# A transformer kernel whose inputs are laid out by the host: one array of weight units, and GpSimd's loads moved forward

## The chip, the cores and the metric

The kernel runs on one core of one Trainium2 chip. The metric is the device time of one execution in microseconds (us), the lower the better.

## The reference, cut to what matters

The input is 256 tokens of width 1024, and a memory of 256 rows of width 1024. Two blocks follow each other, all in float32:

- first block: a gated feed-forward network (FFN, `h + 0.5 * (silu(n @ gate) * (n @ up)) @ down`, inner width 2816, `n` the RMS-normed `h`), a mixer (one projection `w_in` to 5120 columns, 8 heads of stick-breaking attention and 8 of block attention with partial rotary, two sigmoid gates with a bias, and an output projection), and a second FFN;
- second block, two layers: a mixer (even: gated spatial mixing with the 4 x 128 x 128 weights `e_w_s`, and forgetting attention; odd: pooling and a short convolution), cross attention to the normed memory, and an FFN of inner width 2816.

The RMS norm divides by `sqrt(mean(x*x) + 1e-6)` per token and multiplies by a gain per column. Nothing in the change alters what is computed. Layouts made from the inputs by the host (transposes, reorderings) are inputs of the kernel afterwards.

## The kernel before, in words

TensorE multiplies with the activations as stationary tiles (128 x 128, transposed so that the contracted column is on the partitions) and the weights as moving tiles (128 x 512). Each float32 factor is split into a high part (float32r) and a low rest, and each product is made of three matmuls (high x high, high x low, low x high; lines 1897 to 1899, in `products`).

**Units.** All weights are read in one order, `STREAM`, cut into 404 units of 128 x 1024 floats (512 KB). A unit is loaded by SyncE into one of the raw buffers (`raws`: 6 slots in the FFNs, 3 elsewhere), ScalarE copies it into `wh` (the high part, line 712), VectorE subtracts to get `wl` (line 1261), and TensorE multiplies: 2 weight rows of tiles x 2 token tiles x 3 matmuls = 12 matmuls of 512 columns a unit. `split(u)` works four units ahead (`LEAD`). The semaphores `loaded`, `high_done`, `low_done` and `units_used` tie the four engines. Each engine's program is written out in its own order: there is no planner. Each of the four FFNs has 66 units; most of it is a loop whose pass `c` has four gate/up units and two down units. In that loop the hidden activation is transposed by a DMA transpose that ScalarE issues (line 795), rejoined by VectorE (line 1337), and split again (lines 712 and 1343).

**Loads.** SyncE loads each unit by two DMAs of 256 KB: gate and up halves with rows of 1 KB (line 475), down halves and squares with rows of 2 KB (lines 481 and 455). The first unit is loaded in four pieces of 128 KB (line 511).

**Layouts made on the chip.** `x` is loaded in three pieces with tokens on the partitions. For the first norm TensorE transposes it (`xt_first`, line 1955: 16 transposes), ScalarE and VectorE multiply by the gain and split it into `aTh` and `aTl`. The gains arrive as rows: 8 for the first norm, transposed at once (line 2080), and all others through `vrows`, loaded by 13 small DMAs of GpSimd (line 611) and transposed late in the first FFN (line 2089). The memory is transposed by TensorE at the end of the second FFN (16 transposes, `memory_transposes`, line 1955). `e_w_s` is transposed by TensorE (`spatial_weights`, line 2104) between the second and third unit of the first mixer's `w_in`.

**GpSimd's order (around the change).** GpSimd makes `rstd` from the sums of squares (lines 588 and 589), computes the rotary angles, then waits for `cos_arg` at line 636 (ScalarE makes |angle| at line 881, after the first FFN), computes `turn_p` (line 637), and only then issues, each behind a wait for a unit of the first FFN: the gate bias (line 642), `tri` and `causal` (646, 647), `strict` (650) and `e_w_s` (651). Then it makes the `rstd` of the mixer's norm. VectorE's first act in the mixer is to wait for that `rstd` and for the three constant tables, and then it splits units 70 to 73.

Of the kernel before, what the change touches and what calls it, by code (L numbers as in the profile page):

```python
# [45 lines left out]
WARM_UP = (6, 2)  # L46
# [93 lines left out]
def two_block_kernel(nc, d, out):  # L140
    ctx = ExitStack()
    with ctx:
# [82 lines left out]
        gain_rows = scores[0:KT, 0, 0:P]  # L225
# [26 lines left out]
        def kview(ap):  # L252
            return ap.rearrange("(k p) n -> p k n", p=P)

        ffn_w = [tuple(kview(d[n][l]) for n in names) for names, l in (
            (("ffn1_w_gate", "ffn1_w_up", "ffn1_w_down"), 0),
            (("ffn2_w_gate", "ffn2_w_up", "ffn2_w_down"), 0),
            (("w_gate_2", "w_up_2", "w_down_2"), 0),
            (("w_gate_2", "w_up_2", "w_down_2"), 1))]
# [18 lines left out]
        x_loaded = [sem(f"x_loaded{i}") for i in range(3)]  # L278
# [31 lines left out]
        vecs_ready = sem("vecs_ready")  # L310
# [9 lines left out]
        ws_psum = sem("ws_psum")  # L320
        ws_copied = sem("ws_copied")
# [39 lines left out]
        mt_psum = sem("mt_psum")  # L361
        mt_evac = [sem("mt_evac_a"), sem("mt_evac_d")]
# [48 lines left out]
        MEM_BANKS = [7, 0, 1, 6]  # L411
# [20 lines left out]
        def _(sp):  # L432
# [18 lines left out]
            def load_square(u, w, k0, n0):  # L451

                free_raw(u)
                for j in range(2):
                    sp.dma_start(raws[SLOT[u]][:, 512 * j:512 * j + 512],
                                 w[:, k0 + j, n0:n0 + 512]).then_inc(loaded[SLOT[u]], 16)

            def load_chunk(u, w, n0, kts=KT):
                for i in range(kts // 2):
                    load_square(u + i, w, 2 * i, n0)  # L460

            def load_quarters(u, w):

                for i, (kq, h) in enumerate(QUARTERS):
                    free_raw(u + i)
                    for j in range(2):
                        dst = raws[SLOT[u + i]][:, 512 * j:512 * j + 512].rearrange("p (k n) -> p k n", k=2)
                        k0 = 4 * kq + 2 * j
                        sp.dma_start(dst, w[:, k0:k0 + 2, 256 * h:256 * h + 256]).then_inc(loaded[SLOT[u + i]], 16)
# [8 lines left out]
            def load_down(u, f, k, c=0):  # L478
                free_raw(u, c)
                for j in range(2):  # L480
                    sp.dma_start(raws[SLOT[u]][:, 512 * j:512 * j + 512],
                                 ffn_w[f][2][:, bass.ds(k, 1), 512 * j:512 * j + 512])\
                      .then_inc(loaded[SLOT[u]], 16)

            def load_ffn(f):
                u = FIRST[f"ffn{f}"]
                for i in range(4):
                    if f == 0 and i == 0:
                        load_first_unit()
                    else:  # L490
                        load_gate_up(u + i, f, i, 0)
                    if f == 0 and i == 1:

                        sp.dma_start(x[:, :, 512:D], xv[:, :, 512:D]).then_inc(x_loaded[2], 16)
                def load_pass(c):
                    for i in range(4):
                        load_gate_up(u + 4 + i, f, i, c + 1, c)
                    for k in range(2):
                        load_down(u + 8 + k, f, 2 * c + k, c)

                load_pass(0)
                with sp.Fori(1, NFC - 1, 1) as c:
                    load_pass(c)
                for k in range(2):
                    load_down(u + 64 + k, f, 2 * (NFC - 1) + k)

            def load_first_unit():

                for k in range(2):
                    for g in range(2):  # L510
                        sp.dma_start(raw[:, 0, 512 * k + FC * g:512 * k + FC * g + FC], ffn_w[0][g][:, k, 0:FC])\
                          .then_inc(first_loaded if k == 0 else loaded[0], 16)

            sp.dma_start(x[:, :, 0:T], xv[:, :, 0:T]).then_inc(x_loaded[0], 16)
            load_ffn(0)
            w_in, w_sb, w_mo = kview(d["w_in"][0]), kview(d["w_branch_sb"][0]), kview(d["w_branch_moba"][0])
            w_o = kview(d["w_out"][0])
            for m, n0 in enumerate(W_IN_COLS):
                load_chunk(FIRST["w_in"] + 4 * m, w_in, n0)
            for n in range(2):  # L520
                load_chunk(FIRST["branch_sb"] + 2 * n, w_sb, 512 * n, 4)
            for i, (n, g) in enumerate(OUT_MOBA):
                load_square(FIRST["branch_moba"] + i, w_mo, 2 * g, 512 * n)
            for i, (n, g) in enumerate(OUT_8):
                load_square(FIRST["w_out"] + i, w_o, 2 * g, 512 * n)
            load_ffn(1)
            e_in, e_out = kview(d["e_w_in_2"][0]), kview(d["e_w_out_2"][0])
            wkv = [kview(d["xa_wkv_2"][l]) for l in range(2)]
            wq = [kview(d["xa_wq_2"][l]) for l in range(2)]
            wo = [kview(d["xa_wo_2"][l]) for l in range(2)]  # L530
            load_chunk(FIRST["mem_k0"], wkv[0], 0)
            load_chunk(FIRST["mem_v0"], wkv[0], 512)
            for m, n0 in enumerate(E_IN_COLS):
                load_chunk(FIRST["e_in"] + 4 * m, e_in, n0)
            load_chunk(FIRST["mem_k1"], wkv[1], 0)
            load_chunk(FIRST["mem_v1"], wkv[1], 512)
            for i, (n, g) in enumerate(OUT_8):
                load_square(FIRST["e_out"] + i, e_out, 2 * g, 512 * n)
# [2052 lines left out]
```

## Time and profile before

| | us |
|---|---|
| median of 3 runs (lowest, highest) | 1230.85 (1230.56, 1231.96) |
| the profiled execution | 1230.22 |
| its span | 1228.4 |
| TensorE busy | 1210.2 |
| VectorE busy | 777.2 |
| ScalarE busy | 686.9 |
| GpSimd busy | 76.1 |
| mean DMA rate over the span | 186 GB/s |

The profile is of one execution. Busy time of TensorE counts from a matmul's start to its modelled end, which overlaps the next one, so a busy TensorE is not one at its peak: what counts is the step from one matmul's start to the next. Engines in the rows: PE is TensorE (PEld its weight load), DVE VectorE, ACT ScalarE, POOL GpSimd, SP SyncE; a "q" behind the name is the engine's issuing side. `L1897` is line 1897 of the kernel.

### The profile page before, as it was taken

The page shows a single profiled execution, that of the slowest core. Times are in us where ns is not written, and L with a number is a line of the kernel's source. Part 1 is how long each engine was busy: PE and PEld are TensorE (multiplying, and loading weights), DVE is VectorE, ACT ScalarE, POOL GpSimd, SP SyncE. Part 2 cuts the span into 40 slices and gives each one's busy share as a digit, 9 for nine tenths or more (in the row PEclk, how much of TensorE's full clock was granted, in tenths as well). Part 3 has the DMA queues.
Part 4 walks back from the last instruction along what each step waited for, and adds up shares of the span by engine and source line. Part 5 has one row for each costly group of instructions (what it writes and reads, how often), then busy time and mean ns, then how long its engine had stood idle before and what let it go on. Part 6 is the DMA issues. An engine that isn't in the chain of part 4 may idle for free.

```text
span 1228.4 us, 17228 instructions
## 1 busy us (share of the span) xinstructions
PE 1210.2 (99%) x5716; PEld 997.6 (81%) x5716; DVE 777.2 (63%) x1089; ACT 686.9 (56%) x1011; POOL 76.1 (6%) x129
## 2 busy tenths in 40 slices
PE   9999996999999999999999999999999999999998
PEld 7888885877788888888888788888888888888887
DVE  5655554498775655656777767655566666755554
ACT  6555553476555644556666666645455447655543
POOL 0540001000000000000220110000000001000000
PEclk9999998999999999999999999999999999999999
DMA  8976754544446877764655436867754543777771
GB/s 276 257 211 201 202 154 148 180 151 151 143 159 219 240 239 228 218 171 133 198 167 172 138 103 206 236 205 218 222 171 138 188 155 121 220 218 211 222 220 45
DMA packets 204994, 228.88 MB, mean 186 GB/s; under 512 B 51808, under 2 KB 146768, under 8 KB 204944
## 3 DMA queue, kind: packets, MB, share of 16 engines
q1 hardware_dynamic: 164608, 213.70, 55.7%
q10 hardware_dynamic: 38448, 9.77, 4.0%
q0 software_dynamic: 1888, 4.75, 1.4%
q8 instruction: 30, 0.49, 0.2%
q14 instruction: 20, 0.16, 0.0%
HBM read 217.68 MB, written 1.05 MB: 178 GB/s over the span
## 4 chain that ended last, share of the span: by engine, by line
PE 97%; ACT 1%; DVE 1%; DMA 0%; POOL 0%; issue 0%; ACTq 0%; POOLq 0%
PE bank L1897 30%; PE bank L1899 30%; PE bank L1898 30%; PE bank L1955 2%; PE bank L2153 1%; PE bank L2169 1%; PE bank L2140 1%; PE bank L2138 0%; DMA sb_probs<-e_w_s 0%; ACT sb_probs L1180 0%; PE bank L1993 0%; PE bank L2490 0%; PE bank L2074 0%; DVE sb_rmax L1792 0%; PE bank L2479 0%; PE bank L2171 0%
## 5 line engine op out<-in xcount | busy, mean ns | idle before, releaser
L1897 PE MATMUL bank<-sb_wh,sb_aTh 128*128 128x512 f32 (+1 forms) x1132 | 440.3, 389 | 0.0
L1899 PE MATMUL bank<-sb_wh,sb_aTl 128*128 128x512 f32 (+1 forms) x1132 | 434.5, 384 | 0.0
L1898 PE MATMUL bank<-sb_wl,sb_aTh 128*128 128x512 f32 (+1 forms) x1132 | 434.3, 384 | 0.0
L1261 DVE TENSOR_TENSOR sb_wl<-sb_raw,sb_wh 128x1024 fp32r<-128x1024 f32 x271 | 328.0, 1222 | 107.0 <-ACT sb_wh L712 95.9
L712 ACT ACTIVATE sb_wh<-sb_raw 128x1024 fp32r<-128x1024 f32 (+1 forms) x273 | 285.5, 1054 | 115.3 <-PE bank L1899 48.6
L1899 PEld LDWEIGHTS bank<-sb_wh,sb_aTl 128*128 128x128 f32 x1132 | 213.0, 188 | 42.5
L1897 PEld LDWEIGHTS bank<-sb_wh,sb_aTh 128*128 128x128 f32 x1132 | 213.1, 188 | 41.6 <-issue 1.0
L1898 PEld LDWEIGHTS bank<-sb_wl,sb_aTh 128*128 128x128 f32 x1132 | 213.2, 188 | 40.1
L1261 DVE TENSOR_TENSOR sb_wl<-sb_z,sb_wh 128x1024 fp32r<-128x1024 f32 x132 | 158.9, 1222 | 38.7 <-ACT sb_wh L712 38.7
L712 ACT ACTIVATE sb_wh<-sb_z 128x1024 fp32r<-128x1024 f32 x132 | 137.3, 1058 | 65.6 <-PE bank L1899 45.6
L774 ACT ACTIVATE sb_junk<-bank,sb_rstd 128x256 f32<-128x256 f32 x88 | 37.0, 472 | 166.2 <-PE bank L1899 166.2
L1897 PE MATMUL bank<-sb_wh,sb_hTh 128*128 128x512 f32 x320 | 124.9, 390 | 0.0
L1899 PE MATMUL bank<-sb_wh,sb_hTl 128*128 128x512 f32 x320 | 124.5, 389 | 0.0
L1898 PE MATMUL bank<-sb_wl,sb_hTh 128*128 128x512 f32 x320 | 124.5, 389 | 0.0
L1324 DVE SCALAR_TENSOR_TENSOR sb_scores<-bank,sb_rstd,sb_junk 128x256 f32<-128x256 f32 x88 | 38.6, 480 | 128.7 <-ACT sb_junk L774 128.7
L1897 PE MATMUL bank<-sb_wh,sb_yTh 128*128 128x512 f32 x192 | 77.6, 404 | 0.0
L1899 PE MATMUL bank<-sb_wh,sb_yTl 128*128 128x512 f32 x192 | 75.1, 391 | 0.0
L1898 PE MATMUL bank<-sb_wl,sb_yTh 128*128 128x512 f32 x192 | 74.9, 390 | 0.0
L1899 PEld LDWEIGHTS bank<-sb_wh,sb_hTl 128*128 128x128 f32 x320 | 60.1, 188 | 12.5
L1897 PEld LDWEIGHTS bank<-sb_wh,sb_hTh 128*128 128x128 f32 x320 | 60.1, 188 | 12.4
L1898 PEld LDWEIGHTS bank<-sb_wl,sb_hTh 128*128 128x128 f32 x320 | 60.1, 188 | 12.3
L712 ACT ACTIVATE sb_aTh<-bank,sb_vecs 128x256 fp32r<-128x256 f32 x72 | 28.4, 475 | 39.4 <-PE bank L1955 39.4
(241 smaller groups left out, 929.0 us busy)
## 6 DMA issues: line engine op xcount, KB each, us to landing
sb_raw<-w_in SPq DMA_DIRECT2D x80, 256.0 KB, 3.0
sb_z<-ffn_w_down SPq DMA_DIRECT2D x64, 256.0 KB, 4.0
sb_z<-w_down SPq DMA_DIRECT2D x64, 256.0 KB, 3.9
sb_raw<-w_gate SPq DMA_DIRECT2D x54, 256.0 KB, 3.3
sb_raw<-w_up SPq DMA_DIRECT2D x54, 256.0 KB, 4.1
sb_raw<-ffn_w_gate SPq DMA_DIRECT2D x53, 256.0 KB, 3.7
sb_raw<-ffn_w_up SPq DMA_DIRECT2D x53, 256.0 KB, 4.3
sb_raw<-e_w_in SPq DMA_DIRECT2D x40, 256.0 KB, 3.0
```

The source lines that it names most:

```text
L712: return act.activation(dst, src, ACT.Copy, scale=scale)
L774: act.activation(silu[:, t, :], bank[first_bank + t][:, 0:FC], ACT.Silu, scale=rs(norm, t))\
L1261: dve.tensor_tensor(wl[:, u % NSPLIT, :], raws[SLOT[u]], wh[:, u % NSPLIT, :].bitcast(F32), ALU.subtract).then_inc(low_done, 1)
L1324: dve.scalar_tensor_tensor(hid[:, t, :], bank[first_bank + t][:, FC:2 * FC], rs(norm, t), silu[:, t, :], ALU.mult, ALU.mult).then_inc(h_re ...
L1897: pe.matmul(dst, lh, w_hi, start=start, stop=False)
L1898: pe.matmul(dst, lh, w_lo, start=False, stop=False)
L1899: return pe.matmul(dst, ll, w_hi, start=False, stop=stop)
L1955: ins = pe.transpose(dst[:, T * j + P * t:T * j + P * t + P], tiles(j, t), ident[:])
L2140: pe.matmul(bank[4 + i % 2][:, P:3 * P], q[:, P:T], k[:, 0:T], start=True, stop=True).then_inc(at.s_psum, 1)
L2153: ins = pe.transpose(bank[6][:, tok(j)], probs[:, i % 4, tok(j)], ident[:])
L2169: pe.matmul(bank[7][r, a:a + T], v[:, 0, c], pT[:, 0:T], start=True, stop=False)
```

## The change

The host now packs inputs before the launch. All weights are one array `h_units` [404, 128, 1024] in reading order, so a unit is one contiguous block whose partition rows are 4 KB, and SyncE loads it by one DMA. `h_xT` and `h_memT` are `x` and the memory with columns on the partitions; `h_vecs` [128, 114] holds all gains and small vectors as columns; `h_wsT` is `e_w_s` transposed; `h_wf` are the eight forget-gate columns.

On the chip:

- TensorE no longer transposes `x` for the first norm, the gains, `vrows`, `e_w_s` or the memory. Its warm-up is 11 matmuls on zeros in one run (before: 6, the first transposes, 2).
- For the first norm, ScalarE and VectorE split `xT` from SBUF, one 128 x 256 tile at a time. The squares are made from `xT` (two ScalarE operations of 128 x 1024), added up by GpSimd (four additions), then TensorE sums over the partitions by four matmuls with 8 columns (`sum_squares`, after the fourth unit), and VectorE copies the sums out.
- `x` itself, needed only at the end of the first FFN, is loaded behind unit 9. `ident` is loaded behind unit 3.
- The memory is loaded twice: as before, for its squares, and transposed (1 MB more) by four GpSimd loads in the second FFN.
- GpSimd's wait for `cos_arg` and the operation behind it are moved behind the loads of the bias, the tables and `e_w_s`.

The core of the diff:

```diff
-WARM_UP = (6, 2)
+WARM_UP = 11
...
-            def load_gate_up(u, f, i, chunk, c=0):
+            def load_unit(u, c=0):
                 free_raw(u, c)
-                dst = raws[SLOT[u]].rearrange("p (k g n) -> p g k n", k=2, g=2)
-                for g in range(2):
-                    sp.dma_start(dst[:, g], ffn_w[f][g][:, 2 * i:2 * i + 2, bass.ds(FC * chunk, FC)])\
-                      .then_inc(loaded[SLOT[u]], 16)
+                at = u if isinstance(c, int) and c == 0 else u + 6 * c
+                sp.dma_start(raws[SLOT[u]].unsqueeze(1), units[bass.ds(at, 1)].rearrange("u p n -> p u n"))\
+                    .then_inc(loaded[SLOT[u]], 16)
...
+                    if f == 0 and i == 0:
+                        sp.dma_start(xT[:, 2:4, :], d["h_xT"][:, 2:4, :]).then_inc(xt_in[1], 16)
                     if f == 0 and i == 1:
-                        sp.dma_start(x[:, :, 512:D], xv[:, :, 512:D]).then_inc(x_loaded[2], 16)
+                        sp.dma_start(xT[:, 4:KT, :], d["h_xT"][:, 4:KT, :]).then_inc(xt_in[2], 16)
...
                 load_pass(0)
+                if f == 0:
+                    for t in range(NT):
+                        sp.dma_start(x[:, t, :], xv[:, t, :]).then_inc(x_in, 16)
...
+            for h in range(2):
+                a = h * KT * T // 2
+                pool.wait_ge(xsq_done, h + 1)
+                link(pool.tensor_tensor(xsq[:, a:a + 2 * T], xsq[:, a:a + 2 * T], xsq[:, a + 2 * T:a + 4 * T], ALU.add))
+                pool.tensor_tensor(xsq[:, a:a + T], xsq[:, a:a + T], xsq[:, a + T:a + 2 * T], ALU.add).then_inc(xsq_added, 1)
             token_rstd(0, 0)
...
-            pool.wait_ge(cos_arg, 1)
-            pool.tensor_scalar(turn_p[:], turn_p[:], -1.0, float(np.pi / 2), ALU.mult, ALU.add).then_inc(cos_arg, 1)
-
             bg = d["b_gate"]
...
             pool.wait_ge(units_used, 60)
             pool.dma_start(strict[:], d["c_strict"]).then_inc(consts_in, 16)
-            pool.dma_start(ws_raw, d["e_w_s_2"][0].rearrange("g t s -> t g s")).then_inc(ws_in, 16)
+            pool.dma_start(wsT[:, :, :], d["h_wsT"]).then_inc(ws_in, 16)
+
+            pool.wait_ge(cos_arg, 1)
+            pool.tensor_scalar(turn_p[:], turn_p[:], -1.0, float(np.pi / 2), ALU.mult, ALU.add).then_inc(cos_arg, 1)
+
             token_rstd(1, 1)
...
-            act.dma_start(ident[:], d["c_ident"]).then_inc(ident_in, 16)
-            act.dma_start(gain_rows, d["ffn1_norm"][0].rearrange("(k p) -> k p", p=P)).then_inc(gain_in, 16)
-            act.dma_start(x[:, :, T:512], xv[:, :, T:512]).then_inc(x_loaded[1], 16)
+            act.dma_start(xT[:, 0:2, :], d["h_xT"][:, 0:2, :]).then_inc(xt_in[0], 16)
+            act.dma_start(vecs[:], d["h_vecs"]).then_inc(vecs_in, 16)
...
+            act.wait_ge(vecs_in, 16)
+            act.wait_ge(xt_in[0], 16)
+            first_xt_high(0, 1)
+            act.wait_ge(first_loaded, 16)
             copy(wh[:, 0, 0:512], raw[:, 0, 0:512]).then_inc(first_high, 1)
+            first_xt_high(1, 2)
+            act.wait_ge(loaded[0], 16)
             copy(wh[:, 0, 512:UNIT], raw[:, 0, 512:UNIT]).then_inc(high_done, 1)
+            act.wait_ge(xt_in[1], 16)
+            first_xt_high(2, 4)
+            split(1 - LEAD)
+            act.wait_ge(xt_in[2], 16)
+            first_xt_high(4, KT)
+            split(2 - LEAD)
+            first_squares(0)
+            split(3 - LEAD)
+            first_squares(1)
+            ffn(0)
...
+            def sum_squares():
+                pe.wait_ge(xsq_added, 2)
+                for t in range(NT):
+                    for h in range(2):
+                        a = h * KT * T // 2 + P * t
+                        ins = pe.matmul(bank[7][:, 8 * t:8 * t + 8], xsq[:, a:a + P], ones[:, 0:8], start=h == 0, stop=h == 1)
+                ins.then_inc(xsq_psum, 1)
...
-            chunk(u0, 0, a_ready(1), before={1: lambda: xt_half(1, 1), 2: spatial_weights})
+            chunk(u0, 0, a_ready(1), before={1: lambda: xt_half(1, 1)})
...
-            def memory_transposes(gs):
-                for g in gs:
-                    transposes(bank[MEM_BANKS[g]], lambda j, t: mem_x[:, t, tok(2 * g + j)]).then_inc(mt_psum, 1)
```

## Rows read from the trace of the kernel before

**Rows 1.** The page: engines' busy time and share; queue q10: packets, MB, share.
```profile
PE 1210.2 (99%) x5716; PEld 997.6 (81%) x5716; DVE 777.2 (63%) x1089; ACT 686.9 (56%) x1011; POOL 76.1 (6%) x129
q10 hardware_dynamic: 38448, 9.77, 4.0%
```

**Rows 2.** TensorE's waits: line, what ended it: us in total, times, longest.
```profile
PE bank L2104 <- DMA sb_probs<-e_w_s: 10.7, 1, 10.7
PE bank L2074 <- POOL sb_half_neg L576: 1.3, 1, 1.3
```

**Rows 3.** The chain that ended last: start us, us, what.
```profile
403.75 0.44 PE bank L1993 x4
...
559.26 0.44 PE bank L1993 x4
559.70 1.31 PE bank L1955 x12
```

**Rows 4.** Timeline, 197 to 213 us: start, us, instruction, idle before it.
```profile
197.73 0.39 PE L1899 MATMUL bank<-sb_wh,sb_aTl 128*128 128x512 f32 x1
199.91 0.20 POOL L637 TENSOR_SCALAR sb_turn_p<-sb_turn_p 128x16 f32<-128x16 f32 x1 [122.77 <-ACT sb_turn_p L881]
203.93 0.78 POOL L651 DMA_DIRECT2D sb_probs<-e_w_s x1
205.06 0.72 POOL L589 TENSOR_TENSOR sb_rstd<-sb_msq,sb_half_neg 128x2 f32<-128x2 f32 x1
208.17 1.23 DVE L1261 TENSOR_TENSOR sb_wl<-sb_raw,sb_wh 128x1024 fp32r<-128x1024 f32 x1 [10.65 <-DMA sb_strict<-c_strict]
208.84 1.12 PE L2104 MATMUL bank<-sb_ident,sb_probs 128*128 128x128 f32 x4 [10.72 <-DMA sb_probs<-e_w_s]
212.02 0.39 PE L1897 MATMUL bank<-sb_wh,sb_aTh 128*128 128x512 f32 x1
```

**Rows 5.** Stretches: us, busy of PE, PEld, DVE, ACT, POOL, PEclk, DMA share, GB/s.
```profile
209.00:211.50 2.50, 2.50 (x9) 2.12 (x10) 0.39 (x1) 1.51 (x3) 0.31 (x1) 0.50 0.42 108
14.00:22.00 8.00, 8.00 (x37) 6.63 (x36) 5.12 (x9) 7.55 (x12) 0.90 (x2) 1.00 1.09 361
```

**Rows 6.** Timeline of TensorE, 0 to 21 us.
```profile
1.31 2.93 PE L2074 MATMUL bank<-sb_zeros 128*128 128x512 f32 x6 [1.31 <-POOL sb_half_neg L576]
15.51 0.39 PE L1897 MATMUL bank<-sb_wh,sb_aTh 128*128 128x512 f32 x1
20.95 0.39 PE L1897 MATMUL bank<-sb_wh,sb_aTh 128*128 128x512 f32 x1
```

**Rows 7.** Timeline of the start on ScalarE and VectorE.
```profile
6.40 0.63 ACT L712 ACTIVATE sb_wh<-sb_raw 128x512 fp32r<-128x512 f32 x1
11.82 1.06 ACT L712 ACTIVATE sb_wh<-sb_raw 128x1024 fp32r<-128x1024 f32 x1 [0.82 <-DMA sb_raw<-ffn_w_up]
12.91 1.23 DVE L1261 TENSOR_TENSOR sb_wl<-sb_raw,sb_wh 128x1024 fp32r<-128x1024 f32 x1 [0.65 <-ACT sb_wh L712]
```

**Rows 8.** DMA issues of 0 to 22 us: KB each, median us to landing.
```profile
sb_x<-x SPq DMA_DIRECT2D x1, 256.0 KB, 3.4
```

**Rows 9.** Groups of ScalarE and VectorE, 2 to 26 us: busy us, mean ns | idle.
```profile
L712 ACT ACTIVATE sb_aTh<-bank,sb_vecs 128x256 fp32r<-128x256 f32 x8 | 3.2, 470 | 2.0 <-PE bank L1955 2.0
L1274 DVE SCALAR_TENSOR_TENSOR sb_aTl<-bank,sb_vecs,sb_aTh 128x256 fp32r<-128x256 f32 x8 | 3.4, 478 | 7.8 <-ACT sb_aTh L712 7.8
```

**Rows 10.** One pass of an FFN loop: the DMA transpose and its users.
```profile
100.67 1.25 ACTq L795 DMA_TRANSPOSE sb_probs<-sb_probs  x1
107.58 0.69 DVE L1343 TENSOR_TENSOR sb_hTl<-sb_probsT,sb_hTh 128x512 fp32r<-128x512 f32 x1 [0.99 <-ACT sb_hTh L712]
114.12 0.84 ACT L774 ACTIVATE sb_junk<-bank,sb_rstd 128x256 f32<-128x256 f32 x2 [4.37 <-PE bank L1899]
```

**Rows 11.** DMA issues of the whole span, as rows 8.
```profile
sb_raw<-w_in SPq DMA_DIRECT2D x80, 256.0 KB, 3.0
sb_probs<-sb_probs ACTq DMA_TRANSPOSE x36, 5.2
```

More of the change, by code:

```diff
@@ L504, in load_ffn @@
                 for k in range(2):
-                    load_down(u + 64 + k, f, 2 * (NFC - 1) + k)
+                    load_unit(u + 64 + k)
             def load_first_unit():
                 for k in range(2):
[L510 to L514, printed above, removed]
@@ L552, in _ @@
+                    sp.dma_start(raw[:, 0, c], units[0, :, c]).then_inc(first_loaded if k == 0 else loaded[0], 16)
+            for name, _ in STREAM:
+                if name.startswith("ffn"):
+                    load_ffn(int(name[3:]))
+                else:
+                    load_units(name)
             ov = out[0].rearrange("(t p) c -> p t c", p=P)
@@ L2017, in ffn @@
                     first_unit()
-                chunk(u, FFN_FIRST_BANK[f], a_ready(norm), before={1: lambda: xt_half(norm, 1)}, begun=1 if f == 0 else 0)
+                    chunk(u, FFN_FIRST_BANK[f], a_ready(norm), begun=1)
+                    sum_squares()
+                    pe.wait_ge(ident_in, 16)
+                else:
+                    chunk(u, FFN_FIRST_BANK[f], a_ready(norm), before={1: lambda: xt_half(norm, 1)})
                 gate_up(0, lambda: transpose_hidden(0))
@@ L2566, with k_tiles, weight_units, put @@
 RSTD_ORDER = {0: 0, 1: 1, 2: 2, 9: 3, 10: 4, 3: 5, 4: 6, 5: 7, 6: 8, 7: 9, 8: 10}
[L2568 removed]
[5 rows of a table removed]
+INPUTS = ["x", "positions", "b_gate", "final_norm", "mem_2", "e_b_f_2", "e_g_v_2", "o_w_pool_2"]
+def k_tiles(a):
+    return a.reshape(-1, P, a.shape[-1]).transpose(1, 0, 2)
+def weight_units(inputs):
+    units = np.empty((TOTAL, P, UNIT), np.float32)
+    filled = [0]
+    def put(tiles):
+        units[filled[0]] = tiles.reshape(P, UNIT)
+        filled[0] += 1
+    def square(w, k0, n0):
+        put(k_tiles(w)[:, k0:k0 + 2, n0:n0 + 512])
+    def chunk(w, n0):
+        for k in range(0, w.shape[0] // P, 2):
+            square(w, k, n0)
+    def ordered(w, order):
+        for n, g in order:
+            square(w, 2 * g, 512 * n)
+    def quarters(w):
+        for kq, h in QUARTERS:
+            put(k_tiles(w)[:, 4 * kq:4 * kq + 4, 256 * h:256 * h + 256])
+    def ffn(gate, up, down):
+        both = np.stack([k_tiles(gate), k_tiles(up)], axis=2)
+        down = k_tiles(down)
+        def gate_up(c):
+            for i in range(4):
+                put(both[:, 2 * i:2 * i + 2, :, FC * c:FC * c + FC])
+        gate_up(0)
+        for c in range(1, NFC):
+            gate_up(c)
+            for k in range(2):
+                put(down[:, 2 * (c - 1) + k])
+        for k in range(2):
+            put(down[:, 2 * (NFC - 1) + k])
+    w = {name: inputs[name][0] for name in ("ffn1_w_gate", "ffn1_w_up", "ffn1_w_down", "w_in", "w_branch_sb",
+                                            "w_branch_moba", "w_out", "ffn2_w_gate", "ffn2_w_up", "ffn2_w_down",
+                                            "e_w_in_2", "e_w_out_2", "o_w_in_2", "o_w_out_2")}
+    wq, wkv, wo = (inputs[f"xa_{name}_2"] for name in ("wq", "wkv", "wo"))
+    gate, up, down = (inputs[f"w_{name}_2"] for name in ("gate", "up", "down"))
+    ffn(w["ffn1_w_gate"], w["ffn1_w_up"], w["ffn1_w_down"])
+    for n0 in W_IN_COLS:
+        chunk(w["w_in"], n0)
+    for n in range(2):
+        chunk(w["w_branch_sb"], 512 * n)
+    ordered(w["w_branch_moba"], OUT_MOBA)
+    ordered(w["w_out"], OUT_8)
+    ffn(w["ffn2_w_gate"], w["ffn2_w_up"], w["ffn2_w_down"])
+    chunk(wkv[0], 0)
+    chunk(wkv[0], 512)
+    for n0 in E_IN_COLS:
+        chunk(w["e_w_in_2"], n0)
+    chunk(wkv[1], 0)
+    chunk(wkv[1], 512)
+    ordered(w["e_w_out_2"], OUT_8)
+    quarters(wq[0])
+    ordered(wo[0], OUT_4)
+    ffn(gate[0], up[0], down[0])
+    for n0 in O_IN_COLS:
+        chunk(w["o_w_in_2"], n0)
+    ordered(w["o_w_out_2"], OUT_8)
+    quarters(wq[1])
+    ordered(wo[1], OUT_4)
+    ffn(gate[1], up[1], down[1])
+    assert filled[0] == TOTAL
+    return units
```

242 lines of the change are left out of this document (74 added, 168 removed), and 5 rows, old and new, of the table INPUTS.

## The prediction

> **What bounds the kernel now.** I read the page first. TensorE is busy for 1210.2 of the span's 1228.4 us [rows 1], and the chain of work that ended last is almost all matmuls. So a microsecond counts only if TensorE waits for it or works in it. Next, the step in an FFN loop. From the transposes at 403.75 to those at 559.26 the chain runs through 57 units, 684 matmuls, in 559.26 - 404.19 = 155.07 us: 0.2267 us a matmul, 2.72 us a unit [rows 3]. 404 units x 2.72 = 1099 us is fixed, because the change leaves every weight matmul in place. Then TensorE's own waits: one of 10.7 us for the load of `e_w_s`, and 1.3 us for the first memset [rows 2]. The reader should see in the timeline why the long one exists: GpSimd sits for 122.77 us at its `turn_p` operation, is released at 199.91, issues its loads only then, the last (`e_w_s`) at 203.93, and TensorE, idle since the matmul of 197.73, starts the four transposes at 208.84 [rows 4]. The clock granted in 209.0 to 211.5 is 0.50, that is 1.2 of 2.4 GHz [rows 5], so the stall costs more than its length.
>
> **Part 1: the stall before the third unit of `w_in`.** `e_w_s` is no longer transposed and the loads are issued by units 30 to 60 of the first FFN. Without the stall the matmul after that of 197.73 starts at 197.96, and the seventh at 197.96 + 6 x 0.2267 = 199.32. It starts at 212.02 [rows 4]. Saved: 12.70 us; the transposes and the slow matmuls are inside.
> What is late next there? VectorE must split unit 70 behind the mixer's `rstd`; TensorE wants it at 197.96 + 2 x 2.72 = 203.40. `turn_p` ends at 200.11 as before. GpSimd then needs the two operations that before lay between the end of its last issue (203.93 + 0.78 = 204.71) and 205.78: 1.07 us, so 201.2; VectorE's split takes 1.23 and ends at about 202.5 [rows 4]. That is 0.9 us early, so I price it at 0 (a miss costs its own length, and ScalarE's splits of units 71 to 73 have 2.5 us or more). The table loads that held VectorE until 208.17 landed long before. The queues moved past: GpSimd's eight issues now lie in the first FFN, where nobody waits for GpSimd. SyncE's unit loads share the DMA engines with them for about 2 MB in 100 us, which is little beside what the engines can move (361 GB/s, [rows 5]).
>
> **Part 2: the memory.** Twelve transposes took 1.31 us of the chain, and another group of four costs the 0.44 us that every group of four in the chain has [rows 3]: 1.75 us saved. ScalarE and VectorE lose two copies each. The 1 MB more is loaded in four pieces by GpSimd while TensorE works; the DMA engines move 186 GB/s on average and 361 when they are full [rows 5], and that slack is the cover. One transpose of gains costs a quarter of 0.44: 0.10 us saved.
>
> **Part 3: the start.** Before, unit 2 begins at 15.51 and unit 4 at 20.95, exactly 24 steps later [rows 6], so from 15.51 on TensorE never waits. What must be found is unit 2's new start.
> Landing: the first 256 KB take 3.4 us from the issue at about 0.74 [rows 8]. Later in the start the engines move 361 GB/s with rows of 1 and 2 KB [rows 5]; the first unit came by four issues of 128 KB each, the new issues carry 256 or 512 KB. I take 360 GB/s from 2.5 us on: `xT[0:2]`, the vectors and the first half unit by 4.3; the second half 5.0; `xT[2:4]` 5.7; unit 1 7.1; `xT[4:8]` 8.6; unit 2 10.0.
> ScalarE: a 128x256 copy 0.47, less from SBUF, say 0.42 [rows 9]; a 512-wide high part 0.63; a unit 1.06 [rows 7]. From 4.3: tile 0 4.7, half unit 5.35, tile 1 5.8, half 6.4, tiles 2, 3 7.25, unit 1 8.3, tiles 4 to 7 from 8.6 to 10.3, unit 2 11.35, squares 12.4, unit 3 13.5, squares 14.5.
> VectorE: unit 1's low part at 9.6, four tiles at 0.44 until 11.3, unit 2 12.6, unit 3 14.7.
> TensorE: 11 warm-ups. Six take 2.93 with a last one of about 0.8, so 0.43 each at the slow clock [rows 6]; eleven occupy it from 1.31 to 6.0. Unit 0 is then done before 9.6; unit 1 runs 9.7 to 12.4; unit 2 starts at 12.75 behind VectorE, unit 3 at 15.47, and ends at 18.19. Before it ended at 20.95: 2.76 us.
> Added: `sum_squares`. The trace has no such group in this place. Lower bound: four matmuls of 8 columns at the pace of transposes, 0.44 us [rows 3]. Upper bound: four matmuls at the slow clock with the wait on GpSimd, 4 x 0.43 [rows 6]. I take 0.6, near the lower end, because these are narrow. GpSimd's two last additions follow 14.5; even at 1.5 us each they end before 18.19. Behind it stand `rstd` and the first silu: sums out at 19.1, `rstd` 20.2, silu on both tiles 21.1, unit 6's high part 22.2 and low part 23.4, wanted at 24.2. Cost 0 with 0.8 us to spare; without the cover it costs its lateness once.
> Net of the start: 2.76 - 0.6 = 2.15 us saved. Bounds: if the landings stay as they were (unit 2's data at 11.82) ScalarE and VectorE end unit 2 at 12.9 and 14.1, and 1.4 - 0.6 = 0.8 is left. If the clock rises as late as 3 us after unit 1 has begun, twelve matmuls at 0.43 make unit 1 5.2 us long, unit 2 starts at 14.9, and nothing is left (0.6 - 0.6). With no data wait at all it is 3.0.
>
> **Part 4: 404 loads of 4 KB rows.** In the loops TensorE does not wait for loads now, so a quicker load buys nothing: 0. That a matmul's step depends on the DMA traffic is spoken against by the stretch from 14 to 22 us: the DMA engines are full [rows 5] and the step is 0.2267 [rows 6]. I take 0, with -1 to +1 us over the span for both ends.
>
> **Sum** against the profiled execution: 12.70 + 1.75 + 0.10 + 2.15 = 16.70; 1230.22 - 16.70 = 1213.5. The profiled execution is 0.6 below the median of the runs shown; I put half of that on top: 1213.8.
>
> **Rivals.**
> A, a new wait takes the old one's place: unit 70 or 71 is late after all, because `rstd` or ScalarE's splits come later than read above. For it: only 0.9 us of room, and only 3 raw slots outside the FFNs. Against: the chain of operations is the same as before and each is measured. A wait of 2 to 5 us with some matmuls at the slow clock gives 1216 to 1220.
> B, the start gains nothing or loses: TensorE idles between unit 0 and unit 1 and its clock is low when the work comes; also the `rstd` late for the first silu. Loses 2 to 4 us of my 2.15: 1216 to 1218.
> C, slower than before: the DMA transposes of the FFN loops come late behind 4 KB rows. The place is the wait of VectorE for the transposed planes in 36 passes. A transpose is issued at 100.67 and its low part is ready at 108.27; TensorE wants it when the fourth gate/up unit ends, 114.1 [rows 10]. So 5.8 us of room; the transposes take 5.2 us to land [rows 11]. With T us to landing each pass loses T - 11; the kernel is slower than before from 16.7 / 36 = 0.46 us above 11, T = 11.5, and at T = 13 it ends at 1286. Each transpose has about 38448 / 36 / 16 = 67 packets per engine [rows 1]; if each waited for one row of 4 KB, which lasts 4096 / (361e3 / 16) = 0.18 us, that would be 12 us on top. Against it: only the units freed meanwhile can stand in the way, two in 5 us, 16 rows an engine, 2.9 us: T stays near 8.
> The Trainium skill (DMA: Bandwidth & Descriptors, "Queues, rings and completion order") says that a DMA engine serves its queues in turn and drains a whole packet from one before switching. By this rule alone rival C is the mechanism that would bite; what this trace shows are its 1 and 2 KB rows only, so it can't tell how large rows weigh.
> D, the packed array is read slowly or loads late: outside the FFNs a unit has 3 slots, 8.16 us a turn, of which ScalarE and VectorE take 2.3. Two loads of 256 KB take 3.0 us each now [rows 11]; one of 512 KB would have to take over 5.9 us to hold TensorE up. At 6.9 it costs a third of a microsecond for 140 units, 47 us: about 1260. Nothing in the trace speaks for it.
> E, the layout changes but the stall stays (the wait is not what held GpSimd): about 1226. The 122.77 us wait names its cause plainly.
>
> **Chances.** My forecast 0.72 (1212 to 1215.5); A 0.09; B 0.12; C 0.03; D 0.02; E 0.02. The range 1210.5 to 1218 holds the forecast, most of B and the milder half of A, and leaves out below 2 in 10. Runs of this kernel tell 0.2% (2.5 us) from no change: faster 0.95, within it 0.01, slower 0.04.
>
> **What would show it.** Right: no wait of TensorE over 1 us after the start; no GpSimd wait of a hundred microseconds in front of the bias loads but one in front of `turn_p`, with the loads already issued; units 68 to 71 at 2.72 us steps and a granted clock of 1.00 there; unit 4's first matmul near 18.8; an unchanged step in the loops; no transposes at the end of the second FFN. Wrong: TensorE idle at unit 70, a first matmul of unit 2 after 14 us, transposes landing in over 9 us, or a step of the loops other than 0.227, on which all else rests.

## The result, and the profile after

| | before | after |
|---|---|---|
| median (lowest, highest), us | 1231.4 (1230.56, 1232.4) | 1218.28 (1218.04, 1220.94) |
| the profiled execution | 1230.22 | 1218.1 |
| its span | 1228.4 | 1216.3 |

Ratio 0.9898, 95% interval 0.9881 to 0.9915: 13.1 us faster. Forecast were 1213.8 and a range of 1210.5 to 1218.0. The sign and three of the four parts hold. The start was forecast 2.15 us shorter and is 2.12 longer.

The page of the kernel after, engines (busy us, share), which answers to [rows 1]:

```profile
PE 1206.0 (99%) x5689; PEld 994.0 (82%) x5689; DVE 775.3 (64%) x1088; ACT 682.7 (56%) x1003; POOL 73.2 (6%) x123
```

TensorE's waits after, against [rows 2]: the 10.7 us for `e_w_s` are gone, and a wait of 2.9 us has come for ScalarE's very first output.

```profile
PE bank L1875 <- ACT sb_wh L651: 2.9, 1, 2.9
```

The account comes from landmarks: the same group of matmuls in the chain of both kernels, by its start. Before (start us, us, what), beside 403.75 and 559.26 of [rows 3]:

```profile
26.56 0.44 PE bank L1993 x4
182.09 0.44 PE bank L1993 x4
189.47 0.87 PE bank L1955 x8
221.72 0.87 PE bank L1955 x8
583.27 0.87 PE bank L1955 x8
```

and after:

```profile
28.68 0.44 PE bank L1945 x4
184.21 0.44 PE bank L1945 x4
191.49 0.87 PE bank L1906 x8
211.04 0.90 PE bank L1906 x8
393.01 0.44 PE bank L1945 x4
548.90 0.44 PE bank L1945 x4
571.15 0.87 PE bank L1906 x8
```

Subtract them in order: +2.12, +2.12, +2.02, -10.68, -10.74, -10.36, -12.12. So the start costs 2.12; the transposes of `vrows` saved 0.10; the stall 12.70; a loss of 0.38 came in the second FFN, which nobody had forecast; the memory saved 1.76. The end stands at -12.1. The other 1.0 us of the 13.1 is how far the profiled executions lie from the medians (1.2 and 0.2 us). The start is the least certain of these numbers: the first landmark lies at 26.56, 27.21 and 27.09 us in three kernels that start in the same way (before, e1, e7 below), and at 28.68, 28.98 and 29.20 in three that share the new start (after, e3, e5). The means differ by 2.0, the nearest pair by 1.5.

**The stall.** Timeline of the kernel after, as [rows 4]:

```profile
94.76 0.61 POOL L575 DMA_DIRECT2D sb_gates<-b_gate  x1 [24.05 <-PE bank L1852]
...
176.88 0.54 POOL L584 DMA_DIRECT2D sb_wsT<-h_wsT  x1
201.92 0.20 POOL L587 TENSOR_SCALAR sb_turn_p<-sb_turn_p 128x16 f32<-128x16 f32 x1 [24.50 <-ACT sb_turn_p L827]
...
203.24 3.50 DVE L1202 TENSOR_TENSOR sb_wl<-sb_raw,sb_wh 128x1024 fp32r<-128x1024 f32 x3 [3.71 <-POOL sb_rstd L523]
203.40 0.39 PE L1850 MATMUL bank<-sb_wh,sb_aTh 128*128 128x512 f32 x1
```

The loads are issued between 94.76 and 176.88 now. From `turn_p` to VectorE's split it takes 203.24 - 201.92 = 1.32 us (forecast: 201.2 - 199.91 = 1.29), and TensorE passes through without a gap.

**The start.** Timeline of the kernel after, against [rows 6] and [rows 7]: the first copy of ScalarE waits 4.61 us for the vectors.

```profile
7.56 0.51 ACT L651 ACTIVATE sb_aTh<-sb_gates,sb_vecs 128x256 fp32r<-128x256 f32 x1 [4.61 <-DMA sb_vecs<-h_vecs]
...
8.69 1.19 PE L1875 MATMUL bank<-sb_wh,sb_aTh 128*128 128x512 f32 x2 [2.85 <-ACT sb_wh L651]
...
14.01 1.22 DVE L1202 TENSOR_TENSOR sb_wl<-sb_raw,sb_wh 128x1024 fp32r<-128x1024 f32 x1
15.76 0.39 PE L1850 MATMUL bank<-sb_wh,sb_aTh 128*128 128x512 f32 x1
...
18.02 2.27 POOL L537 TENSOR_TENSOR sb_gates<-sb_gates 128x512 f32<-128x512 f32 x1
...
22.02 1.06 PE L1933 MATMUL bank<-sb_ones,sb_gates 128*128 128x8 f32 x8 [0.66 <-POOL sb_gates L538]
22.93 0.49 PE L1850 MATMUL bank<-sb_wh,sb_aTh 128*128 128x512 f32 x1
```

The operation of 14.01 makes unit 2's low part, and the matmul of 15.76 is unit 2's first. The issues of the first DMAs up to 12 us (KB, median us to landing), and three stretches as in [rows 5]:

```profile
sb_gates<-h_xT SPq DMA_DIRECT2D x1, 512.0 KB, 8.7
...
sb_vecs<-h_vecs ACTq DMA_DIRECT2D x1, 57.0 KB, 6.3
```

```profile
3.00:4.00 1.00, 1.00 (x3) 0.75 (x3) 0.00 (x0) 0.00 (x0) 0.00 (x0) 1.00 1.01 195
4.00:5.00 1.00, 1.00 (x4) 0.77 (x3) 0.00 (x0) 0.00 (x0) 0.00 (x0) 1.00 0.88 194
...
9.00:10.00 1.00, 1.00 (x3) 0.81 (x3) 1.00 (x3) 1.00 (x3) 0.00 (x0) 0.50 1.01 414
```

The eleven warm-ups end at 5.83. TensorE then had no work for 2.85 us, and behind that the granted clock is 0.50 from 9 to 11 us, that is 1.2 GHz. The kernel before moved little in the same stretch too:

```profile
4.00:5.00 1.00, 1.00 (x5) 0.81 (x5) 0.00 (x0) 0.18 (x1) 0.00 (x0) 1.00 0.84 244
```

**The second FFN.** Timeline of one of its passes, after: the transpose is issued at 451.88, 0.95 us behind a GpSimd load of the transposed memory. The matmul that needs the low part (ready at 463.46 + 0.69 = 464.15) starts 0.44 behind its predecessor instead of 0.227.

```profile
450.93 0.57 POOL L603 DMA_DIRECT2D sb_gates<-h_memT  x1 [7.47 <-PE bank L1852]
451.88 1.92 ACTq L734 DMA_TRANSPOSE sb_probs<-sb_probs  x1
...
463.46 0.69 DVE L1284 TENSOR_TENSOR sb_hTl<-sb_probsT,sb_hTh 128x512 fp32r<-128x512 f32 x1 [0.70 <-ACT sb_hTh L651]
463.84 0.39 PE L1852 MATMUL bank<-sb_wh,sb_aTl 128*128 128x512 f32 x1
464.28 0.49 PE L1850 MATMUL bank<-sb_wh,sb_hTh 128*128 128x512 f32 x1
```

In all four passes with such a load VectorE gets the planes 9.7 to 10.5 us after the transpose's issue; in a quiet pass it is 5.1 us. VectorE's waits for the transposed planes from 380 to 560 us, before, then after (total, times, longest):

```profile
DVE sb_probsT L1337 <- DMA sb_probs<-sb_probs: 3.2, 2, 2.0
```

```profile
DVE sb_probsT L1278 <- DMA sb_probs<-sb_probs: 21.1, 6, 5.5
```

### The profile page after: what moved, and what is told of

Read it like the earlier page. It is cut to its first block, busy times and chain, and to the rows that moved or that the text cites. A ratio compares the mean times of both kernels' runs of the same rounds, so it can differ in the third digit from the quotient of the medians.

```text
span 1216.3 us, 16432 instructions
## 1 busy us (share of the span) xinstructions
PE 1206.0 (99%) x5689; PEld 994.0 (82%) x5689; DVE 775.3 (64%) x1088; ACT 682.7 (56%) x1003; POOL 73.2 (6%) x123
## 4 chain that ended last, share of the span: by engine, by line
PE 97%; ACT 1%; DMA 1%; DVE 1%; POOL 1%; issue 0%; SPq 0%; POOLq 0%
PE bank L1850 30%; PE bank L1852 30%; PE bank L1851 30%; PE bank L1906 2%; PE bank L2083 1%; DMA sb_gates<-h_xT 1%; PE bank L2099 1%; PE bank L2070 1%; PE bank L2068 0%; ACT sb_probs L1121 0%; POOL sb_gates L537 0%; PE bank L1945 0%; PE bank L2408 0%; POOL sb_gates L538 0%; DVE sb_rmax L1745 0%; PE bank L2397 0%
## 5 line engine op out<-in xcount | busy, mean ns | idle before, releaser
L651 ACT ACTIVATE sb_aTh<-bank,sb_vecs 128x256 fp32r<-128x256 f32 x64 | 25.1, 475 | 45.1 <-PE bank L1906 45.1
```

Of the source, the lines that this page charges most:

```text
L651: return act.activation(dst, src, ACT.Copy, scale=scale)
```

## The experiments

Times are medians; "before" in the same sessions was 1231.61 (e1 to e3), 1231.15 (e4 to e7, e9) and 1231.67 us (the last three).

**e1_pool_alone: the kernel before, GpSimd's wait moved, nothing else.**

```diff
-            pool.wait_ge(cos_arg, 1)
-            pool.tensor_scalar(turn_p[:], turn_p[:], -1.0, float(np.pi / 2), ...)
 (loads of b_gate, tri, causal, strict, e_w_s)
+            pool.wait_ge(cos_arg, 1)
+            pool.tensor_scalar(turn_p[:], turn_p[:], -1.0, float(np.pi / 2), ...)
```

> The kernel before with one edit: GpSimd's wait for cos_arg and the turn_p operation stand behind its loads. Theory (the stall is the wait in front of the loads): TensorE's 10.7 us wait goes, with the slow-clock matmuls behind it; the four transposes of e_w_s stay (0.44 us, 0.1 to get in). 12.7 - 0.5 = 12.2 us less: 1219.2 us. That would make this one move about the whole gain of the changed kernel (13.1 us). Rival A (a new wait takes its place at unit 70): 4 to 8 us less only, with a TensorE wait at 203 us. Unit 4's first matmul stays at 20.95 us.

Measured: 1218.87, ratio 0.99 (0.9883 to 0.9917). Its chain:

```profile
182.75 0.44 PE bank L1994 x4
...
210.12 0.87 PE bank L1956 x8
```

Against before +0.66, then -11.60: the move alone saves 12.26 us, and that is 12.70 less the 0.44 of the transposes of `e_w_s`, which this kernel keeps. The +0.66 is scatter of the start, which this edit doesn't touch. All the host's layouts together bring 1218.87 - 1218.28 = 0.6 us, which is less than the width of either interval.

**e2_units_alone: the kernel before with the packed array and one load of 4 KB rows a unit.**

```diff
-                for g in range(2):
-                    sp.dma_start(dst[:, g], ffn_w[f][g][:, 2 * i:2 * i + 2, bass.ds(FC * chunk, FC)])...
+                sp.dma_start(raws[SLOT[u]].unsqueeze(1), units[bass.ds(at, 1)].rearrange("u p n -> p u n"))...
```

> The kernel before with one edit: the weights come as the packed array, one load of 512 KB with 4 KB rows a unit (the first unit in two pieces). Theory (TensorE waits for no load in steady state): 0, 1231.4 us within 1.5 us, loop step 0.2267 us, TensorE's wait of 10.7 us still there. Rival D (late loads or a slow packed array): later splits and waits of TensorE outside the FFNs, over 1235 us. Rival C (late DMA transposes): TensorE waits in the FFN loops. For the start: if 4 KB rows themselves make the first microseconds slow, unit 2 begins 1 to 3 us after 15.51; if the order and the small vector load of the changed kernel do, it stays within 0.5 us of 15.51.

Measured: 1232.8, ratio 1.001 (1.0 to 1.0019). Its chain:

```profile
28.88 0.44 PE bank L1936 x4
...
184.40 0.44 PE bank L1936 x4
```

The FFN lasts 155.52 us between its transposes, before 155.53: large rows don't change the step. What this kernel loses is in the start: unit 2 begins at 17.82, 2.3 us behind 15.51, which is the sign that the expectation had set for "4 KB rows themselves make the first microseconds slow". There is no `h_vecs` and no `xT` in this kernel. TensorE waits 1.2 us for the piece of `x` on ScalarE's queue, which lands 7.5 us after its issue (before: 5.4), although the engines move 310 GB/s from 3 to 4 us (before: 285). The edit changes the size of a load (512 KB for two of 256) together with its rows, so which of the two delays the other transfers stays open.

**e3_turn_back: the kernel after, with the wait put back in front of the loads** (the edit of e1 reversed).

> The changed kernel with the cos_arg wait and the turn_p operation put back in front of GpSimd's loads. Theory (the tables' late landing is a second stall under the first): VectorE waits for the constant tables until about 210 us, unit 70's low part comes at 211.5 instead of 204.5, TensorE waits about 6 us in front of unit 70 and then runs some matmuls at the slow clock: 7 to 8 us more, 1226 us. Rival (only the transposes of e_w_s needed these loads): no change, 1218.3 us.

Measured: 1230.5, ratio 0.9987 (0.9976 to 0.9998). `turn_p` is released at 202.19 after 130.54 us, and then (timeline):

```profile
210.65 3.50 DVE L1202 TENSOR_TENSOR sb_wl<-sb_raw,sb_wh 128x1024 fp32r<-128x1024 f32 x3 [10.85 <-DMA sb_strict<-c_strict]
211.93 0.79 PE L1850 MATMUL bank<-sb_wh,sb_aTh 128*128 128x512 f32 x1 [6.06 <-DVE sb_wl L1202]
```

The stall is back by another door: VectorE waits for the last table, and TensorE for VectorE, 6.06 us where about 6 were expected. Against the kernel after, the landmark behind `w_in` is 8.9 us later (219.96 for 211.04), and 0.3 of that is the start: the stall costs 8.6 us where 7 to 8 were expected. What the expectation lacked is the second FFN, 160.86 us long instead of 155.89, with a wait of 3.4 us for a late transpose (see e4). That is the other 5.0 us of this execution (1232.02).

**e4_squares_from_x: the squares made by ScalarE from `x`, as before the change,** and `x` loaded behind unit 3; no additions of GpSimd, no `sum_squares`.

```diff
-            first_squares(0)
...
-                    sum_squares()
...
+                if f == 0:
+                    act.wait_ge(x_in, 32)
+                token_ssq(norm, x)
```

> The changed kernel with the first norm's squares made as before: x is loaded behind unit 3, ScalarE squares it with its own row sums, and the additions on GpSimd, the four TensorE matmuls and VectorE's copy are gone. Theory (the new way of summing costs TensorE 1.73 us: 0.82 us of waiting for GpSimd and 0.9 us of matmuls): unit 4 begins at 21.2 instead of 22.93 us, 1216.6 us. Rival (the 1 MB of x in front of units 4 and 5 is as dear, or GpSimd was not what was waited for): unit 4 at 22.5 us or later, 1218 us or more. Either way unit 2 stays at 15.8 us, because nothing before it is touched.

Measured: 1221.98, ratio 0.9928. The start did what was expected (27.10 us at the first landmark, -1.58); the second FFN took it back and more:

```profile
400.55 1.28 ACTq L726 DMA_TRANSPOSE sb_probs<-sb_probs  x1
400.67 0.61 POOL L595 DMA_DIRECT2D sb_gates<-h_memT  x1 [17.08 <-PE bank L1842]
415.18 0.79 DVE L1270 COPY sb_probsT<-sb_probs 128x512 uint16<-128x512 uint16 x2 [9.62 <-DMA sb_probs<-sb_probs]
...
416.67 0.69 DVE L1276 TENSOR_TENSOR sb_hTl<-sb_probsT,sb_hTh 128x512 fp32r<-128x512 f32 x1 [0.69 <-ACT sb_hTh L643]
417.49 0.49 PE L1840 MATMUL bank<-sb_wh,sb_hTh 128*128 128x512 f32 x1 [3.52 <-DVE sb_hTl L1276]
```

```profile
408.00:412.00 4.00, 4.00 (x20) 3.30 (x18) 0.00 (x0) 0.00 (x0) 0.74 (x1) 1.00 1.33 99
```

From the transpose's issue to the operation that makes the low part are 416.67 - 400.55 = 16.1 us, 107.58 - 100.67 = 6.9 before [rows 10]. This is the first of four passes; in the other three VectorE gets the planes 9.4 to 11.1 us after the issue, and TensorE does not wait for them. In the stretch behind it the DMA engines are marked busy (1.33) but move 99 GB/s. TensorE waits 3.52 us and then works at a mean granted clock of 0.80 from 416 to 420 us: the FFN lasts 161.0 us instead of 155.5.

**e5_memt_phase: the kernel after, memory loads at other units of the pass** (theory: a GpSimd load issued beside a transpose delays it; the bias loads of the first FFN, at this other place of the pass, delayed none).

```diff
             for i in range(4):
-                pool.wait_ge(units_used, FIRST["ffn1"] + 9 + 6 * i)
+                pool.wait_ge(units_used, FIRST["ffn1"] + 12 + 6 * i)
                 pool.dma_start(memT[:, 2 * i:2 * i + 2, :], ...)
```

and the plain memory loads at 36, 42, 48, 54.

> The changed kernel with the eight memory loads moved within the second FFN: the transposed ones 3 units later in their passes (12, 18, 24, 30 instead of 9, 15, 21, 27), the plain ones to units 36 to 54. Theory M (a GpSimd load issued at the moment of the DMA transpose holds the transpose up): VectorE's waits for the transposed planes in the second FFN fall from 21.1 us in 6 times (longest 5.5) to under 5 us, as in the kernel before, and the stray runs 3 us above the others are gone; the median stays at 1218.3 us, since TensorE did not wait in the profiled run. Rival (4 KB rows alone hold the transposes up): the waits stay near 20 us.

Measured: 1218.33, ratio 0.9891. The waits, as above:

```profile
DVE sb_probsT L1280 <- DMA sb_probs<-sb_probs: 5.1, 2, 3.5
```

The waits fell from 21.1 to 5.1 us (expected: under 5), and the longest of them is in the first pass, whose load of GpSimd is issued at 410.76, only just before VectorE takes the planes (411.02). The FFN is 155.51 us long again (after: 155.89), so the 0.38 came back; the profiled start is 0.52 later than in the kernel after, though the edit doesn't touch it, and the median stays. The other passes had had just enough room. The edit moves both groups of loads: that the load at the transpose's issue is the one that counts, and not the plain one 8.2 us behind it, was not tested. In e4 the transpose was late before the plain load came (issued 400.55, plain load 408.84).

**e7_mem_on_e1: e1 and the memory part, weights still loaded in rows of 1 and 2 KB.**

> e1_pool_alone (weights in 1 and 2 KB rows, start as before) with the memory part of the change: the transposed memory is loaded by GpSimd at units 9, 15, 21, 27 of the second FFN, TensorE's 16 transposes and the four copies are gone. Theory M (the load at the transpose's moment is enough): VectorE's waits for the planes in the second FFN rise from 2.4 us to 10 us or more. Theory R (it takes 4 KB rows as well): they stay under 5 us. TensorE saves 1.42 us as in the changed kernel: 1217.4 us, if no wait of TensorE comes of it.

Measured: 1216.6, ratio 0.9877: 2.3 us under e1 (transposes 1.76). VectorE waits 20.4 us in 6 waits here too, the longest 5.0, so the added GpSimd loads are a sufficient trigger without any 4 KB row. With 4 KB rows the longest were 5.5 to 9.7 us (after, e3, e4, e6, e8) and TensorE waited in four of these five. That the rows lengthen the delay is suggested by this and not shown.

**e9_squares_phase: e4 and e5 together.**

> e4_squares_from_x with the memory loads of e5. e4 lost 5.5 us in the second FFN to a transpose that landed 14 us after its issue. Theory: that loss goes and the 1.6 us won at the start are kept: 1216.7 us, loop of the second FFN 155.5 us long again. Rival (the loss has another cause): 1219 us or more.

Measured: 1216.32, ratio 0.9876 (0.9859 to 0.9892), as expected: the 1.6 us of e4's start are kept once the transposes are free, longest wait 2.8. So adding the squares on GpSimd and summing them on TensorE costs 2.0 us (e5 less e9).

**e6_gain_first: the 8 gain columns loaded ahead of `xT`, the other 106 behind `ident`.**

```diff
+            act.dma_start(vecs[:, 0:KT], d["h_vecs"][:, 0:KT]).then_inc(vecs_in, 16)
             act.dma_start(xT[:, 0:2, :], d["h_xT"][:, 0:2, :]).then_inc(xt_in[0], 16)
-            act.dma_start(vecs[:], d["h_vecs"]).then_inc(vecs_in, 16)
```

> The changed kernel with the 8 gains of the first norm loaded first on ScalarE's queue (32-byte rows), then xT[0:2], and the other 106 columns behind ident on SyncE's queue. Theory V (the 57 KB load of 456-byte rows is what the start waits for and what makes the first 3 us slow): ScalarE starts at about 5.9 instead of 7.56 us, 2 to 5 us moves over 240 GB/s instead of 177, xT[4:8] lands 1 us or more before 11.28, unit 2 starts near 14.5 instead of 15.76 us. Rival L (the big loads themselves land late, about 2 us behind their last byte): ScalarE starts earlier but xT[4:8] still lands at 11.3 and unit 2 stays at 15.4 to 15.8 us. The squares' 1.7 us stay in both.

Measured: 1221.02, ratio 0.9918. First copy at 6.03 instead of 7.56, `xT[4:8]` landed at 10.2 instead of 11.3, unit 2 at 14.27, first landmark 27.55 (-1.13), as theory V had it; then a wait of 2.0 for a late transpose in the second FFN, which is 159.4 us long. That loss hid the gain in the time, so the edit was repeated with e5's:

**e11_gain_phase: e6 and e5 together.**

> The changed kernel with two edits: the eight gain columns are loaded before xT[0:2] and the rest of the vectors behind ident, and the memory is loaded at other units of the second FFN (transposed planes at units 12 to 30, plain ones at 36 to 54). If the late vectors cost the start 1.1 us, and the losses of the run with the gains first were only late DMA transposes, this ends 1.1 us below the run that only moved the memory loads: 1218.3 - 1.1 = 1217.2, with VectorE's waits for transposed planes at most about 5 us in the second FFN and that FFN 155.5 us long by its transposes. If the gains' gain is eaten by something else: 1218.3 or above.

Measured: 1216.55, ratio 0.988 (0.9863 to 0.9898): 1.8 below e5, 1.1 expected. A stretch and the timeline of its start:

```profile
3.00:4.00 1.00, 1.00 (x3) 0.75 (x3) 0.00 (x0) 0.00 (x0) 0.00 (x0) 1.00 1.04 364
```

```profile
6.84 0.99 PE L1880 MATMUL bank<-sb_wh,sb_aTh 128*128 128x512 f32 x2 [0.46 <-ACT sb_wh L655]
...
13.95 0.47 PE L1855 MATMUL bank<-sb_wh,sb_aTh 128*128 128x512 f32 x1
```

From 3 to 4 us the engines move 364 GB/s instead of 195; TensorE's gap is 0.46 instead of 2.85 us and the granted clock stays 1.00; unit 2 starts at 13.95 instead of 15.76.

**e8_xt_contig: the kernel after, `xT` in three contiguous arrays.**

> The changed kernel, but xT lies in three contiguous arrays, so that the partition rows of a piece follow each other in DRAM instead of standing 8 KB apart. If the pitch of those rows is what holds the DMA rate at 141 to 195 GB/s from 2 to 5 us, then the rate there rises to 230 to 285 GB/s as before the change, xT[0:2] lands in 4 instead of 5.1 us, unit 2 starts at about 15 and the kernel ends at 1217.5. If it is not the pitch: the same rates and 1218.3.

Measured: 1222.82 (two runs), ratio 0.9926, because a transpose came late again (wait of 3.6; the second FFN lasts 162.2 us). For the question, the stretches, and unit 2's first matmul:

```profile
3.00:4.00 1.00, 1.00 (x3) 0.75 (x3) 0.00 (x0) 0.00 (x0) 0.00 (x0) 1.00 0.66 168
4.00:5.00 1.00, 1.00 (x4) 0.77 (x3) 0.00 (x0) 0.00 (x0) 0.00 (x0) 1.00 1.06 404
...
14.19 0.39 PE L1850 MATMUL bank<-sb_wh,sb_aTh 128*128 128x512 f32 x1
```

The pitch of `xT` isn't what makes 3 to 4 us slow: that stretch moves 168 GB/s without it (195 after), and 364 (e11) once the 456-byte rows of the vectors are out of it. Behind it the contiguous pieces do come quicker: 404 GB/s against 194 at 4 to 5 us. And the start gains: the vectors, whose own load is the same as in the kernel after, land 5.0 instead of 6.3 us behind their issue, and unit 2 begins at 14.19, 1.57 sooner. The time hides this, but this one edit does to the start nearly what gains first do (1.5 to 1.8).

**e10_all_fixes: gains first, contiguous `xT`, squares from `x`, memory loads moved.**

> The changed kernel with every mend of the start and of the memory: gains first, xT as three contiguous arrays, squares from x by ScalarE as before (x behind unit 3), memory loads at other units. Theory: the parts add up. Gains first bring 1.1, the squares 1.6 to 1.7, the memory's phase keeps both: 1218.3 - 1.1 - 1.6 = 1215.6; contiguous xT brings 0 to 0.8 more, so 1214.8 to 1215.6, with the first hidden-row transposes at 25.2 to 26.0 us. Rival: the two start edits cover each other, because the squares' x then competes for the DMA engines: 1216.3 as without the gains.

Measured: 1214.19 (1213.76 to 1214.59), ratio 0.9857 (0.9839 to 0.9875). The fastest version: 4.1 us below the kernel after. Timeline and chain of its start:

```profile
13.20 0.42 PE L1845 MATMUL bank<-sb_wh,sb_aTh 128*128 128x512 f32 x1
```

```profile
24.49 0.44 PE bank L1940 x4
```

The two large parts add up: 2.0 (e9) and 1.8 (e11), 3.8 of the 4.1 us. Contiguous `xT`, worth 1.3 us of start by itself in e8, has about 0.3 left here, so it and gains first shorten the same wait. The time is below the 1214.8 to 1215.6 that were expected. With unit 2 at 13.20 and its first landmark 4.19 us ahead of the kernel after, this is about the start that the prediction had described for the change itself, though without `sum_squares`, for which that start had 0.6 us.

## Why the prediction was right or wrong

**What bounds the kernel: right.** TensorE's step in the loops is unchanged (184.21 - 28.68 = 155.53 us, before 155.53), so nothing but its gaps counted.

**Part 1: right to the digit,** -12.70. e1 shows that the moved wait does it alone, e3 that without the move the rest of the change is worth 1.1 us (1231.61 - 1230.5, with an interval of about 0.2 to 3).

**Part 2: right,** -1.76 and -0.10 for 1.75 and 0.10. The sentence that the extra 1 MB hides behind slack in the DMA engines failed: bytes were free, the moment was not. The load stands beside the DMA transpose in each of four passes. Cost 0.38 in the kernel after's profiled execution, 5.5 in e4.

**Part 3: this is the step that failed,** forecast -2.15, measured +2.12. By its own terms:
- Unit 2 at 15.76, forecast 12.75: 3.0 us. The landings were wrong. I let data arrive at 360 GB/s from 2.5 us on, a rate that the trace of before shows only from 7 us on (244 GB/s at 4 to 5, shown above), and had the vectors in by 4.3, because I priced their 57 KB by the bytes; they landed at 1.19 + 6.3 = 7.5. The rate from 3 to 5 us was 195 GB/s. The big pieces were late too: `xT[4:8]` was forecast for 8.6 and landed at 2.59 + 8.7 = 11.3, in e11 at 9.9. With the gains first (e11) unit 2 comes 1.8 us sooner, with contiguous `xT` and without the squares (e10) 0.75 sooner still, and the last 0.45 to my 12.75 stay open.
- The slow clock is inside these 3.0 and is the small part of them. The late vectors opened a gap of 2.85 us without work, and unit 0 then took from 8.69 to 13.01 (unit 1's first matmul), 4.3 us. But in e11, at a granted clock of 1.00, it took 6.84 to 11.08, as long, because TensorE waited 0.98 us for unit 1's low part. In the kernel after the low parts of units 1 and 2 were ready at 12.52 and 15.23, and their matmuls began at 13.01 and 15.76: without the slow clock about 0.5 us at most would have been won.
- `sum_squares`: from the end of unit 3 (15.76 + 24 x 0.2267 = 21.20) to 22.93 are 1.73 us, forecast 0.6. Four matmuls of 8 columns are eight records of f32 here, and GpSimd's additions were 1.3 to 2.3 us each, which I allowed at "even 1.5". I also counted only the last two: the first two held GpSimd until 18.07, while the second squares were ready at 16.81. They ended at 21.97, and TensorE waited.
- A remaining 0.14 lies between unit 4 and the first landmark.

Together these make 3.0 + 1.13 + 0.14 = 4.27 us, the distance between forecast and trace. Two signs that the prediction had named as wrong came true: a first matmul of unit 2 after 14 us, and transposes landing in over 9 us (VectorE gets four of them 9.7 us or more after their issue).

Why the vectors landed late is not settled. Taking them out of the way (e11) helps, contiguous `xT` with the vectors left as they were (e8) helps nearly as much, and e2, which has neither, loses 2.3 us in the start when the units come in 4 KB rows. So the units' loads may be what holds the others up; a kernel with the old rows for the first units and the new `xT` was not run.

The Trainium skill (DMA: Bandwidth & Descriptors, "Specifications") wants at least 512 B a transfer for full rate. The runs agree in direction: rows of 456 B stood in the slow stretch and left it with e11; but the eight gain columns in e11, rows of 32 B and 4 KB in all, did not hurt. The runs don't separate row size from the size of the load or its place in the queue.

**Part 4: right in the loops,** 0 there (e2: 155.52 against 155.53). For both ends it allowed 1 us, and e2's start alone is 2.3 later in its profiled execution (1.7 against e1's).

**Sum.** -16.70 forecast, -12.1 in the trace; the upper bound I gave the start, 0, was not wide enough, because the late landing and the sum were bounded one at a time and came together.

**Rivals.** B had the right place and nearly the right time (1216 to 1218, the start loses what it should gain) and 0.12 of the chance; the measured 1218.28 is just above its upper end. Its mechanism, an idle TensorE and then a low clock, did appear, before unit 0 instead of between units 0 and 1, but it is worth at most 0.5 of the 4.27 us; that B's number fits is in good part luck. C had the right limit (some 11 us to landing) and the wrong trigger: in most of the 36 passes nothing is late, and in those of the second FFN where a GpSimd load starts beside the transpose the limit is touched. Where it was passed, its rule T - 11 holds well: in e4 T is 415.18 - 400.55 = 14.6, and TensorE waits 3.52. The sentence "a transpose next to ordinary DMAs needs nothing" of the Trainium skill (DMA: Bandwidth & Descriptors, "Rules for kernel authors") is about correctness; for time, e4 shows up to 16.1 us instead of 6.9. A, D and E did not come: no wait at unit 70, no load late outside the FFNs.

## What to carry to other kernels

Look first for an engine that waits in front of its own loads: here moving one wait gave 12.7 of 13.1 us, and new layouts for all weights gave nothing in the loops. Price each first-needed transfer by its own landing, not its share of a byte rate, and put ahead only the columns that the first operation reads. When a load is added to a loop, ask which transfer that an engine waits for is under way at its moment, and put it in the other half of the pass; a median that doesn't move is no sign that the room is still there.

## What the runs showed of the hardware that I had not expected

- With a plain GpSimd load of 256 KB issued within 1 us of it, a DMA transpose took 8.6 to 14.6 us until VectorE could use it (after, e4, e7), where 5.1 were normal; the worst, in e4, had 16.1 us to the low part. With the loads at another place of the pass, the longest wait fell from 5.5 to 3.5 us (e5), with e4's edit from 9.6 to 2.8 (e9).
- A GpSimd addition of 128x512 took 1.32 and 2.27 us, one of 128x256 1.61 and 1.59. The Trainium skill (GPSIMD Engine Reference, "3.1 Elementwise — side-by-side cycle accounting": an addition of 2048 columns takes 4497 ns) would give, as an estimate by length, 1.1 and 0.6 us; the trace is above both, and the measurement decides.
- After 2.85 us without a matmul TensorE's granted clock was 0.50 for about 3 us, and after 1.9 us in e7 as well (0.50 from 9 to 11 us); after gaps of 0.46 (e11) and 0.99 us (e8) it stayed at 1.00.
- The granted clock of the profile doesn't tell everything in the first microseconds: in e2 the matmuls from 11.22 to 12.93 stand 0.43 us apart, the step of a granted 0.50, while it reads 1.00. In e11 the step is 0.23 from 7.66 us on, so there the 1.00 holds.
- With the 57 KB of vectors in the way the engines moved 168 to 199 GB/s from 3 to 4 us (six kernels), without them 350 to 375 (e6, e10, e11).
